# A transformer block kernel with its mixer and second attention put in a new order

## The chip, the core and the metric

The kernel runs on one NeuronCore of a Trainium2 chip. It has a matmul engine (TensorE, PE in the profile), a vector engine (VectorE, DVE), an activation engine (ScalarE, ACT), GpSimd (POOL), and queues for transfers (SP starts those of the weights). Each engine works through its own instructions in order, and they wait for one another by semaphores. Matmuls write to PSUM, eight banks of 128 x 512 floats. The metric is the device time of one launch in microseconds, lower is better.

## What is computed

The reference is a first block (sliding window attention, a gated unit with spatial mixing, two convolutional feed-forward nets) and a second block, all on 256 tokens of 1024 features in float32. The change is in the second block's mixer (a chunked state space scan in both directions, with a gate z) and its attention, and in one step of attention that the first block uses too.

```python
def ssd_mixer(z, xbc, dt_raw, conv_w, conv_b, dt_bias, a_log, d_skip, norm_w):
    xbc = jax.nn.silu(depthwise_conv_centred(xbc, conv_w, conv_b))     # 5 taps
    xs, Bm, Cm = jnp.split(xbc, (D_SSM, D_SSM + SSM_GROUPS * SSM_STATE), axis=-1)
    ...
    y_f = ssd_scan(X, dt[:, :, 0], A[0], Bm, Cm)
    y_b = flip(ssd_scan(flip(X), flip(dt[:, :, 1]), A[1], flip(Bm), flip(Cm)))
    y = y_f + y_b + X.astype(jnp.float32) * d_skip.astype(jnp.float32)[:, None]
    y = y.reshape(b, l, D_SSM)
    return rmsnorm(y * jax.nn.silu(z.astype(jnp.float32)), norm_w)

def ssd_scan(X, dt, A, B, C):
    ...
    A_cs = jnp.cumsum(dA, axis=-1)
    Lmat = jnp.exp(jnp.where(tri, A_cs[..., :, None] - A_cs[..., None, :], -jnp.inf))
    CB = jnp.einsum("bclgn,bcsgn->bgcls", Cc, Bc)
    Y_diag = jnp.einsum("bgrcls,bcsgrp->bclgrp", CB[:, :, None] * Lmat, Xd)
    states = jnp.einsum("bcsgn,bgrcs,bcsgrp->bcgrpn", Bc, decay_states, Xd)
    ...
    Y_off = jnp.einsum("bclgn,cbgrpn,bgrcl->bclgrp", Cc, prev, jnp.exp(A_cs))
    return (Y_diag + Y_off).reshape(b, l, h, p)

def window_attention(q, k, v, sink):
    s = jnp.einsum("bnqgrd,bnkgd->bgrnqk", qb, kb).astype(jnp.float32) * (Dh ** -0.5)
    s = jnp.where(valid, s - slopes * jnp.abs(dist).astype(jnp.float32), -jnp.inf)
    m = jnp.maximum(jnp.max(s, axis=-1, keepdims=True), sk)
    p = jnp.exp(s - m)
    probs = p / (jnp.sum(p, axis=-1, keepdims=True) + jnp.exp(sk - m))
    o = jnp.einsum("bgrnqk,bnkgd->bnqgrd", probs.astype(v.dtype), vb)

# second_block, once:
    proj = h @ w_in[i]
    z, xbc, dt_raw, q, k, v = jnp.split(proj, IN_OFFSETS, axis=-1)
    mix = jnp.concatenate([y_ssm.astype(x.dtype), y_attn.astype(x.dtype)], axis=-1) @ w_out[i]
```

## The kernel before

All weights come in 336 units of 128 x 1024 floats, in one fixed order, through a ring of six slots (`raw`). A unit is split in two halves for a threefold product with full precision: `hi_of` (L144, ACT) rounds it, `lo_of` (L149, DVE) takes the rest, and PE multiplies high by high, high by low and low by high. `features` (L166 to L168) makes 128 features of all 256 tokens from a unit, `tokens` 512 (or 256) features of the tokens with the activations held still, `accumulate` (L208) adds to the block's output in banks 0 to 3. A slot is loaded again when `lo_done` counts its unit, and converted again when `unit_used` does. Nothing plans at run time: each engine's function writes out its order by hand, and the order of units in memory is that of their use on PE.

The changed part of the program runs in this order:

- `mixer_in_*`: the value units, the step sizes `dt`, then twelve xbc units in the order 0 to 11 (0 to 7 are X, 8 and 9 are B, 10 and 11 are C), a query or key unit behind each of the first ten. DVE drains a product times the norm's `ROW` into `pad` (L1285), does the first tap (L1289) and four more (L1293); ACT does the silu (L1267), PE transposes, ACT moves the result (L1251). Query and key products are drained at L1303.
- `ssd_*`: four steps k (group k // 2, chunk k % 2) with four batches of four heads, one direction each. POOL builds the masked decays (`la`, L1421), PE sums them to segment sums (`diff`, L1436), ACT takes the exponential (L1501), DVE multiplies with step size and masked product C B (L1556, four heads each) and adds the two directions (L1560). PE multiplies with X (`diagonal`, L1457), with B for the state (`state`, L1466, which needs the weighted input of L1541) and with C (`off`, L1474). ACT scales the latter head by head (L1515), DVE adds up (L1524, L1528).
- `attn2_*`: eight gate units with a batch of scores (`scores`, L667) behind each pair, four heads to a batch, one bank a head. `maxima` adds the distance bias (L761) and reduces (L765), ACT takes exponentials (L720), `divide` normalises block 0 on DVE and `attn_pool` block 1 on POOL (both L742). `turn` transposes (L680), ACT copies (L725), `values` multiplies (L696), `high` and `low` write halves into slots 8 to 15 of `a_hi` and `a_lo`. Between these stand the gate (L1576, L1582), the norm of the mixer's output (L246 to L275), its transposition (`turn_pe`, L230), and its halves (L287, L292) into slots 0 to 7. `wo2` multiplies the sixteen units of w_out, mixer first; the last four are held back and done tile by tile.

The semaphores that the prediction follows are `biased` (a bank of scores may be overwritten), `qk` (a query or key tile is drained), `copied` and `scaled`.

## Time and profile before

| | us |
|---|---|
| median of three runs | 1147.14 |
| fastest, slowest run | 1144.91, 1149.0 |
| the profiled execution, own time | 1148.56 |
| its span, from first to last instruction | 1146.7 |
| mean granted clock of TensorE | 0.983 of 2.4 GHz |

The profile shows one execution. A line of kernel.py stands for a group of instructions; "idle before" is the time for which an engine had nothing to do ahead of one, with the instruction that released it. Matmuls follow each other before the first has left the array, so their pace is the distance of starts, not the duration shown. The granted clock is a mean over a stretch between the two levels of 1.2 GHz (0.5) and 2.4 GHz (1.0).

### The profile page before, as it was taken

How to read it: one execution, taken by the hardware profiler on the slowest of the kernel's cores; microseconds unless marked ns; L12 is line 12 of the kernel's file. 1: busy time of each engine (PE TensorE's matmuls, PEld its weight loads, DVE VectorE, ACT ScalarE, POOL GpSimd, SP SyncE). 2: the span in 40 equal slices, each digit the busy share in tenths (PEclk: the TensorE clock that was granted, in tenths of full speed). 3: DMA queues.
4: the chain of work that ended last, by engine and by line, in shares of the span. 5: the costliest groups of instructions: out<-in, count | busy, mean ns of one | idle time of the engine just before them, and what ended most of it. 6: DMA issues, size and time to landing. Idle time of an engine off the chain costs nothing.

```text
span 1146.7 us, 20585 instructions
## 1 busy us (share of the span) xinstructions
PE 1091.2 (95%) x7226; PEld 984.1 (86%) x7226; DVE 816.3 (71%) x1288; ACT 610.7 (53%) x1058; POOL 129.3 (11%) x139
## 2 busy tenths in 40 slices
PE   8989999999999999999999999897788898999997
PEld 7978999999788997779999998897666787999996
DVE  6758877776743567878777776999877557666664
ACT  6657444444756846656444446544347746444443
POOL 0230111111010012201111110101502200000000
PEclk9999999999999999999999999999899899999999
DMA  8254665655555655435655563554000273655541
GB/s 337 90 190 141 209 197 187 192 192 183 173 194 165 190 179 177 151 111 165 201 184 199 185 201 111 184 184 147 1 9 28 93 222 126 200 184 185 188 157 37
DMA packets 51382, 185.09 MB, mean 161 GB/s; under 512 B 5728, under 2 KB 6240, under 8 KB 51328
## 3 DMA queue, kind: packets, MB, share of 16 engines
q1 hardware_dynamic: 49248, 178.28, 47.2%
q0 software_dynamic: 1504, 5.44, 1.4%
q8 instruction: 35, 0.57, 0.2%
q10 hardware_dynamic: 576, 0.64, 0.2%
q14 instruction: 19, 0.16, 0.0%
HBM read 183.28 MB, written 1.05 MB: 161 GB/s over the span
## 4 chain that ended last, share of the span: by engine, by line
PE 85%; DVE 8%; ACT 4%; issue 2%; DMA 0%; DVEq 0%; SPq 0%; ACTq 0%
PE ps L208 26%; PE ps L166 17%; PE ps L167 17%; PE ps L168 17%; DVE w_lo L149 2%; DVE arena L1556 1%; PE ps L667 1%; PE ps L696 1%; DVE a_lo L389 1%; ACT a_hi L383 1%; ACT arena L720 1%; PE ps L680 1%; PE ps L1466 1%; PE ps L230 1%; PE ps L933 1%
## 5 line engine op out<-in xcount | busy, mean ns | idle before, releaser
L149 DVE TENSOR_TENSOR w_lo<-raw,w_hi 128x1024 fp32r<-128x1024 f32 x336 | 420.3, 1261 | 141.3 <-ACT w_hi L144 141.1
L144 ACT ACTIVATE w_hi<-raw 128x1024 fp32r<-128x1024 f32 x336 | 347.5, 1054 | 170.6 <-PE ps L168 104.0
L166 PE MATMUL ps<-a_hi,w_hi 128*128 128x256 f32 x1408 | 400.8, 285 | 4.6 <-DVE arena L354 3.0
L167 PE MATMUL ps<-a_lo,w_hi 128*128 128x256 f32 x1408 | 399.1, 283 | 0.0
L168 PE MATMUL ps<-a_hi,w_lo 128*128 128x256 f32 x1408 | 399.1, 283 | 0.0
L166 PEld LDWEIGHTS ps<-a_hi,w_hi 128*128 128x128 f32 x1408 | 270.6, 192 | 9.2 <-DVE arena L354 3.1
L167 PEld LDWEIGHTS ps<-a_lo,w_hi 128*128 128x128 f32 x1408 | 270.7, 192 | 2.5
L168 PEld LDWEIGHTS ps<-a_hi,w_lo 128*128 128x128 f32 x1408 | 270.6, 192 | 0.0
L208 PE MATMUL ps<-w_hi,a_hi 128*128 128x512 f32 x496 | 161.9, 400 | 8.2 <-DVE a_lo L1138 2.9
L208 PE MATMUL ps<-w_lo,a_hi 128*128 128x512 f32 x496 | 157.4, 390 | 0.0
L208 PE MATMUL ps<-w_hi,a_lo 128*128 128x512 f32 x496 | 157.3, 390 | 0.0
L208 PEld LDWEIGHTS ps<-w_lo,a_hi 128*128 128x128 f32 x496 | 93.2, 188 | 20.4
L208 PEld LDWEIGHTS ps<-w_hi,a_lo 128*128 128x128 f32 x496 | 93.1, 188 | 20.1
L208 PEld LDWEIGHTS ps<-w_hi,a_hi 128*128 128x128 f32 x496 | 86.3, 189 | 25.1 <-DVE w_lo L149 4.5
L546 POOL TENSOR_TENSOR arena<-arena 128x256 f32<-128x256 f32 x44 | 47.1, 1070 | 309.9 <-ACT arena L533 309.9
L533 ACT ACTIVATE arena<-arena 128x256 f32<-128x256 f32 x44 | 18.5, 420 | 101.7 <-DVE arena L573 101.7
L166 PE MATMUL ps<-w_hi,a_hi 128*128 128x512 f32 (+1 forms) x160 | 60.5, 378 | 0.6 <-DVE a_lo L389 0.6
L538 ACT ACTIVATE a_hi<-arena 128x256 fp32r<-128x256 f32 x44 | 18.4, 419 | 77.8 <-DVE arena L579 77.8
L167 PE MATMUL ps<-w_lo,a_hi 128*128 128x512 f32 (+1 forms) x160 | 59.0, 369 | 0.0
L168 PE MATMUL ps<-w_hi,a_lo 128*128 128x512 f32 (+1 forms) x160 | 58.9, 368 | 0.0
L573 DVE SCALAR_TENSOR_TENSOR arena<-pad,cols,arena 128x256 f32<-128x256 f32 x88 | 42.7, 485 | 10.2 <-DVE arena L569 0.3
L166 PEld LDWEIGHTS ps<-w_hi,a_hi 128*128 128x128 f32 x160 | 30.1, 188 | 8.5 <-issue 3.2
(184 smaller groups left out, 1071.4 us busy)
## 6 DMA issues: line engine op xcount, KB each, us to landing
raw<-in_w SPq DMA_DIRECT2D x336, 512.0 KB, 4.2
row<-in_rows POOLq DMA_DIRECT2D x7, 512.0 KB, 4.1
x<-in_x SPq DMA_DIRECT2D x2, 512.0 KB, 4.3
out<-x SPq DMA_DIRECT2D x4, 256.0 KB, 2.1
misc<-in_misc POOLq DMA_DIRECT2D x1, 512.0 KB, 6.0
arena<-in_ws POOLq DMA_DIRECT2D x1, 512.0 KB, 7.4
tab<-in_tables POOLq DMA_DIRECT2D x1, 320.0 KB, 4.8
tab<-in_tables POOLq DMA_DIRECT2D x1, 256.0 KB, 5.0
```

Source lines behind the costliest of these rows:

```text
L144: act.activation(w_hi[:, s, :], raw[:, s, :], ACT.Copy).then_inc(hi_done, 1)
L149: dve.tensor_tensor(w_lo[:, s, :], raw[:, s, :], w_hi[:, s, :].bitcast(F32), ALU.subtract).then_inc(lo_done, 1)
L166: pe.matmul(o, l_hi, r_hi, start=first, stop=False)
L167: pe.matmul(o, l_hi, r_lo, start=False, stop=False)
L168: return pe.matmul(o, l_lo, r_hi, start=False, stop=last)
L208: mm = pe.matmul(ps[:, 2 * tt + c, :], a[:, slot, t], b[:, s, c * 512:(c + 1) * 512], start=f, stop=z)
L230: mm = pe.transpose(turned(k, base)[:, tt * P:(tt + 1) * P], ybuf[:, tt, k * P:(k + 1) * P], ident)
L383: act.activation(a_hi[:, k, tile(tt)], spun(tt, k), ACT.Copy, scale=gain(g, k)).then_inc(u.next.hi, 1)
L533: act.activation(F_GL[:, b, :], F_CV[:, b, :], ACT.Gelu_apprx_tanh).then_inc(f.gelu, 1)
L538: act.activation(a_hi[:, f_slot(t), :], F_PR[:, b, :], ACT.Copy).then_inc(f.hi, 1)
L546: pool.tensor_tensor(F_GR[:, b, :], F_GL[:, b, :], ROW, ALU.mult).then_inc(f.scaled, 1)
L573: dve.scalar_tensor_tensor(F_CV[:, b, :], pad[:, b, k:k + SEQ], col(k), F_CV[:, b, :], ALU.mult, ALU.add).then_inc(f.conv, 1)
```

## The change

- **Order of units.** The B and C units come first (8, 10, 9, 11), then X. Behind them stand in `FILL` one key unit, four query units and the first four gate units; the last four gate units, k1 and q4 to q7 (`SCAN_UNITS`) are done by PE between steps of the scan and of attention. Gate products get banks of their own.
- **Convolution.** The first tap is done by ACT (`first_tap`), DVE does four.
- **Scan.** The decays are built by ACT (`segment_act`, four activations of 128 x 128 a batch) in place of POOL, eight of the sixteen batches within the mixer projections. A segment sum takes four heads and both directions in two accumulating matmuls with a mask held still (`diff`), so there are eight exponentials in place of sixteen. The two directions' weights are combined before the exponential's product: ACT scales the backward mask (`part_act`), DVE adds the forward one (`combined`) and multiplies once (`mixed`). C B products for both chunks are made in the projections. DVE scales the off-diagonal part (`scaled`) in one operation, and gates by quarters (`gate`).
- **Attention.** The bias and the row maximum of a head's block are one DVE instruction (`tensor_tensor_reduce`) with a read of the accumulator behind it, in both attentions; the queries are divided by the slope beforehand. The second attention's normalisation is done by DVE alone. Its output takes slots 0 to 7, the mixer's 8 to 15, and `wo2` starts with the mixer's.
- **POOL** multiplies X by the skip weight and loads row 6 behind the first gates.

```diff
-N_Z = N_MIX + XT + QT + KVT + 2
-N_WO2 = N_Z + KT
+N_SCAN = N_MIX + 2 + XT + 9
+N_WO2 = N_SCAN + 9
 N_MLP = N_WO2 + 2 * KT
 UNITS = N_MLP + 2 * MT
 assert UNITS % RING == 0
+X_ORDER = (8, 10, 9, 11, 0, 1, 2, 3, 4, 5, 6, 7)
+FILL = ("k0", "z0", "q0", "z1", "q1", None, "q2", "z2", None, "z3", "q3", None)
+SCAN_UNITS = ("z4", "z5", "z6", "z7", "k1", "q4", "q5", "q6", "q7")
...
@@ -758,19 +766,17 @@
             for r in range(REP):
                 h = REP * g + r
                 dve.wait_ge(q.scores, h + 1)
-                dve.scalar_tensor_tensor(A_S[:, g % 3, r, 0:width], dist, -SLOPE[h],
-                                         ps[:, r, 0:width], ALU.mult, ALU.add).then_inc(q.biased, 1)
+                for b in range(TT):
+                    w = slice(at[b], at[b] + P * len(seen[b]))
+                    ins = dve.tensor_tensor_reduce(A_S[:, g % 3, r, w], dist[:, w], ps[:, r, w], -SLOPE[h], LOWEST,
+                                                   ALU.add, ALU.max, stat(0)[:, b * REP + r:b * REP + r + 1])
+                ins.then_inc(q.biased, 1)
...
+    def segment_act(act, j, d):
+        act.wait_ge(d_sem.step, 13)
+        if LA_FREED[j]:
+            act.wait_ge(s_sem.diff, LA_FREED[j])
+        for h in range(4):
+            o = head_at(j, d) + h
+            ins = act.activation(la_of(j, d)[:, h * P:(h + 1) * P], (le, ge)[d], ACT.Copy, scale=dts[:, V_DA, o:o + 1])
+        ins.then_inc(s_sem.la, 1)
+    def part_act(act, j):
+        act.wait_ge(s_sem.cb_out, 2 * (j // 4) + 2)
+        if j >= 2:
+            act.wait_ge(s_sem.m, j - 1)
+        for h in range(4):
+            t = head_at(j, 1) + h
+            ins = act.activation(S_W[:, j % 2, h * P:(h + 1) * P], S_CB[:, j // 2, 1, :], ACT.Copy,
+                                 scale=dts[:, V_DT, t:t + 1])
+        ins.then_inc(s_sem.part, 1)
...
+            fill = FILL[i]
+            if fill == "z0":
+                pe.wait_ge(q.v, TT)
+            if fill and fill[0] == "z":
+                z_pe(pe, int(fill[1:]))
+            elif fill:
+                pe.wait_ge(q.qk, QUERIES.index(fill))
+                query_pe(pe, q, fill)
...
+        def first_tap(i):
+            c = C_XBC + 6 * X_ORDER[i]
+            act.wait_ge(x_sem.copied, i + 1)
+            if i >= 2:
+                act.wait_ge(x_sem.silu, i - 1)
+            act.activation(S_CV[:, i % 2, :], pad[:, i % 2, 0:SEQ], ACT.Identity, bias=cols[:, c + 5:c + 6],
+                           scale=cols[:, c:c + 1]).then_inc(x_sem.first, 1)
...
+                silu(i - 1)
+            first_tap(i)
+            if i == 0:
                 dt_act(act)
+            if i == 1:
+                dt_log_act(act)
                 act.preload_act_table(ACT.Silu)
-            act.wait_ge(x_sem.conv, 5 * j + 5)
...
+            c = C_XBC + 6 * X_ORDER[i]
+            b = i % 2
+            dve.wait_ge(unit_used, x_unit[i] + 1)
+            if i >= 2:
+                dve.wait_ge(x_sem.conv, 4 * i - 4)
+                dve.wait_ge(x_sem.first, i - 1)
+            dve.tensor_tensor(pad[:, b, 2:2 + SEQ], ps[:, x_bank(i), 0:SEQ], ROW, ALU.mult).then_inc(x_sem.copied, 1)
+            lo_to(dve, x_unit[i] + 5)
+            dve.wait_ge(x_sem.first, i + 1)
             for k in range(1, 5):
-                dve.wait_ge(x_sem.conv, 5 * j + k)
+                if k > 1:
+                    dve.wait_ge(x_sem.conv, 4 * i + k - 1)
                 dve.scalar_tensor_tensor(S_CV[:, b, :], pad[:, b, k:k + SEQ], cols[:, c + k:c + k + 1],
                                          S_CV[:, b, :], ALU.mult, ALU.add).then_inc(x_sem.conv, 1)
...
+    def scan_pool(pool):
+        for n in range(4):
+            if n % 2 == 0:
+                pool.wait_ge(x_sem.moved, 6 + 4 * (n // 2))
+            pool.tensor_tensor(eight(y_of(n)), eight(x_of(n)),
+                               heads_bc(misc[:, M_SKIP + 8 * (n // 2):M_SKIP + 8 * (n // 2) + 8], 8, DH),
+                               ALU.mult).then_inc(s_sem.skipped, 1)
...
+        def diff(j):
+            pe.wait_ge(s_sem.la, 2 * j + 2)
+            if j >= 2:
+                pe.wait_ge(s_sem.exp, j - 1)
+            for d in range(2):
+                mm = pe.matmul(ps[:, 4 + j % 2, :], (gt, lt)[d], la_of(j, d), start=d == 0, stop=d == 1)
...
+        diff(0)
+        diff(1)
+        scan_turn_pe(pe)
+        pe.wait_ge(z_sem.silu, 2)
+        pe.wait_ge(x_sem.moved, 9)
+        z_pe(pe, 4)
+        pe.wait_ge(x_sem.moved, 10)
+        state(0)
+        state(1)
+        diagonal(0)
+        diff(2)
+        pe.wait_ge(at2.qk, 5)
+        off(0)
+        pe.wait_ge(d_sem.decay, 1)
+        diagonal(1)
+        diff(3)
+        off(1)
+        diagonal(2)
+        z_pe(pe, 5)
+        diff(4)
+        state(2)
+        diagonal(3)
+        diff(5)
+        state(3)
+        z_pe(pe, 6)
+        diagonal(4)
+        diff(6)
+        off(2)
+        diagonal(5)
+        diff(7)
+        off(3)
+        z_pe(pe, 7)
+        diagonal(6)
         diagonal(7)
...
+        move_act(act, XT - 1)
+        decay_act(act)
+        exponential(0)
+        state_out(0)
+        exponential(1)
+        part_act(act, 1)
+        part_act(act, 2)
+        segment(4)
+        exponential(2)
+        state_out(1)
+        part_act(act, 3)
+        exponential(3)
+        part_act(act, 4)
+        segment(5)
+        exponential(4)
+        halves("z7")
+        state_out(2)
+        segment(6)
+        part_act(act, 5)
+        exponential(5)
+        halves("k1")
+        segment(7)
+        state_out(3)
+        part_act(act, 6)
+        exponential(6)
+        part_act(act, 7)
+        halves("q4")
+        exponential(7)
+        act.preload_act_table(ACT.Silu)
+        act.wait_ge(s_sem.diff, 8)
+        z_act(act, 1)
+        halves("q5")
+        act.preload_act_table(ACT.Sqrt)
...
+        def combined(j):
+            dve.wait_ge(s_sem.part, j + 1)
+            for h in range(4):
+                t = head_at(j, 0) + h
+                w = S_W[:, j % 2, h * P:(h + 1) * P]
+                ins = dve.scalar_tensor_tensor(w, S_CB[:, j // 2, 0, :], dts[:, V_DT, t:t + 1], w, ALU.mult, ALU.add)
+            ins.then_inc(s_sem.w, 1)
+        def mixed(j):
+            dve.wait_ge(s_sem.w, j + 1)
+            dve.wait_ge(s_sem.exp, j + 1)
+            dve.tensor_tensor(S_E[:, j % 2, :], S_E[:, j % 2, :], S_W[:, j % 2, :], ALU.mult).then_inc(s_sem.m, 1)
...
+            dve.tensor_tensor(eight(S_T[:, c, :]), eight(ps[:, OFF_BANK, :]),
+                              heads_bc(ex[:, 2 + c, 8 * g:8 * g + 8], 8, DH), ALU.mult).then_inc(s_sem.scaled, 1)
...
+        combined(0)
+        dve.wait_ge(x_sem.moved, 10)
+        dve.wait_ge(d_sem.decay, 1)
+        weighted(0)
+        mixed(0)
+        weighted(1)
+        halves("z5")
+        combined(1)
+        mixed(1)
+        combined(2)
+        mixed(2)
+        scaled(0)
+        combined(3)
+        weighted(2)
+        halves("z6")
+        mixed(3)
+        scaled(1)
+        total(0)
+        combined(4)
+        weighted(3)
+        mixed(4)
+        total(1)
+        skip(0)
+        halves("z7")
+        combined(5)
+        mixed(5)
+        gate(0)
+        skip(1)
+        scaled(2)
+        gate(1)
+        halves("k1")
+        combined(6)
+        mixed(6)
+        scaled(3)
+        total(2)
+        combined(7)
+        mixed(7)
+        halves("q4")
+        total(3)
+        skip(2)
+        skip(3)
+        gate(2)
+        gate(3)
...
+        pe.wait_ge(s_sem.t, 4)
+        pe.wait_ge(z_sem.silu, 4)
+        pe.wait_ge(at2.qk, 7)
+        both_scores(0)
+        both_scores(1)
+        query("q5", 7)
+        pe.wait_ge(s_sem.exp, 8)
+        turn_pe(pe, mix, tiles=range(4))
+        pe.wait_ge(at2.qk, 8)
+        both_scores(2)
+        query("q6", 7)
+        query("q7", 8)
+        pe.wait_ge(at2.qk, 10)
+        turn_pe(pe, mix, tiles=range(4, KT))
+        pe.wait_ge(mix.lo, KT * mix.n + 4)
         at.turn(0)
         at.turn(1)
-        z_pe(pe, 1, 3)
-        for h in range(0, HEADS, 2):
-            if h == MIX_TURN - 1:
-                pe.wait_ge(at2.biased, HEADS)
-                turn_pe(pe, mix, 0)
-            if h == 8:
-                pe.wait_ge(mix.lo, KT * (mix.n + 1))
...
+        both_scores(3)
+        at.turn(2)
+        at.turn(3)
+        pe.wait_ge(mix.lo, KT * (mix.n + 1))
+        at.values(0)
+        at.values(2)
+        pe.wait_ge(at2.biased, HEADS)
+        wo2(pe, 0)
+        wo2(pe, 1)
+        at.turn(4)
+        wo2(pe, 2)
+        at.turn(5)
+        wo2(pe, 3)
+        at.turn(6)
...
+        query_dve(dve, at2, "k1")
+        query_dve(dve, at2, "q4")
+        halves(-3)
         at.maxima(0)
-        lo_to(dve, N_Z + 7)
-        at.maxima(1)
-        at.divide(0)
-        at.maxima(2)
-        at.divide(1)
-        z_dve(dve)
         norm_dve(dve, mix, 8)
         scale_dve(dve, mix, 8, ybuf)
+        at.maxima(1)
+        query_dve(dve, at2, "q5")
+        halves(-2)
+        halves_dve(dve, mix, 6, tiles=range(4), slot=KT)
+        halves(-1)
+        divide(0)
+        query_dve(dve, at2, "q6")
+        query_dve(dve, at2, "q7")
+        halves_dve(dve, mix, 6, tiles=range(4, KT), slot=KT)
+        at.maxima(2)
+        halves(0)
         at.maxima(3)
+        halves(2)
+        divide(1)
+        halves(4)
+        divide(2)
+        halves(5)
         at.low(0)
-        at.divide(2)
-        lo_to(dve, N_WO2 + 1)
...
+            scan_pool(pool)
+            pool.wait_ge(z_sem.gated, 2)
             load_row(6)
-            ssd_pool(pool)
-            attn_pool(pool, at2, False)
```

VectorE (DVE) in the mixer projections, one xbc unit with its query unit (`pad` is the drained product, `w_lo` the low half of a unit), before:

```order
L149 TENSOR_TENSOR w_lo<-raw,w_hi 128x1024 [waits hi_done]
L1285 TENSOR_TENSOR pad<-ps,arena 128x256 [waits unit_used]
L1289 TENSOR_SCALAR arena<-pad,cols 128x256 [waits xbc_silu,xbc_copied]
L1293 SCALAR_TENSOR_TENSOR arena<-pad,cols,arena 128x256 [waits xbc_conv] x4
L149 TENSOR_TENSOR w_lo<-raw,w_hi 128x1024 [waits hi_done]
L1303 SCALAR_TENSOR_TENSOR arena<-ps,arena 128x256 [waits unit_used]
```

And now:

```order
L1293 SCALAR_TENSOR_TENSOR arena<-ps,cols,arena 128x256 [waits unit_used]
L1416 TENSOR_TENSOR pad<-ps,arena 128x256 [waits xbc_first,xbc_conv,unit_used]
L156 TENSOR_TENSOR w_lo<-raw,w_hi 128x1024 [waits hi_done]
L1422 SCALAR_TENSOR_TENSOR arena<-pad,cols,arena 128x256 [waits xbc_first]
L1422 SCALAR_TENSOR_TENSOR arena<-pad,cols,arena 128x256 [waits xbc_conv] x3
L156 TENSOR_TENSOR w_lo<-raw,w_hi 128x1024 [waits hi_done]
```

The first tap has left DVE (it waits for `xbc_first`), and a low half has moved between drain and taps.

TensorE (PE) in the scan, the second step, before:

```order
L1446 MATMUL ps<-arena 128x128 [waits ssd_cb_out]
L1436 MATMUL ps<-tab,arena 128x128 [waits ssd_exp,ssd_la]
L1436 MATMUL ps<-tab,arena 128x128 x3
L1436 MATMUL ps<-tab,arena 128x128 [waits ssd_exp,ssd_la]
L1436 MATMUL ps<-tab,arena 128x128 x3
L1466 MATMUL ps<-arena 128x512 [waits ssd_state_out,ssd_xdd]
```

And now, a stretch about as long:

```order
L1559 MATMUL ps<-arena,tab 128x512 [waits ssd_exp,ssd_la]
L1559 MATMUL ps<-arena,tab 128x512
L1579 MATMUL ps<-arena 128x512 [waits ssd_state_out,ssd_xdd]
L173 MATMUL ps<-w_hi,a_hi 128x512 [waits lo_done]
L174 MATMUL ps<-w_lo,a_hi 128x512
L175 MATMUL ps<-w_hi,a_lo 128x512
```

Segment sums (L1436, now L1559) are two long matmuls where eight short ones stood, and gate units (L173 to L175, twelve matmuls each) stand between the steps.

VectorE in the second attention, around the norm of the mixer's output (`stq` holds the statistics), before:

```order
L742 TENSOR_TENSOR arena<-arena,stq 128x4x256 [waits attn2_den]
L1582 TENSOR_TENSOR arena<-arena 128x1024 [waits z_silu]
L1582 TENSOR_TENSOR arena<-arena 128x1024
L259 TENSOR_SCALAR st<-st 128x2 [waits pre_sum]
L264 RECIPROCAL st<-st 128x2 [waits pre_root]
L275 TENSOR_SCALAR arena<-arena,st 128x512 [waits pre_inv]
L275 TENSOR_SCALAR arena<-arena,st 128x512 x3
L761 SCALAR_TENSOR_TENSOR arena<-tab,ps 128x512 [waits attn2_scores,attn2_exp,attn2_turned]
```

And now:

```order
L771 ISA arena,stq<-tab,ps 128x256
L771 ISA stq 128x1
L778 TENSOR_TENSOR stq<-stq,misc 128x8 [waits attn2_biased]
L780 TENSOR_SCALAR stq<-stq 128x8 [waits attn2_stat]
L781 TENSOR_TENSOR stq<-misc,stq 128x8
L266 TENSOR_SCALAR st<-st 128x2 [waits pre_sum]
L271 RECIPROCAL st<-st 128x2 [waits pre_root]
L282 TENSOR_SCALAR arena<-arena,st 128x512 [waits pre_inv]
L282 TENSOR_SCALAR arena<-arena,st 128x512 x3
L771 ISA arena,stq<-tab,ps 128x256 [waits attn2_scores]
```

The norm, which stood behind three batches of maxima, now stands between the first and the second, and a batch is eight pairs of a fused operation and a read (both L771).

## Rows read from the trace of the kernel before

**Rows 1.** The page, parts 1 and 5: busy time, share, instructions; one group.
```profile
PE 1091.2 (95%) x7226; PEld 984.1 (86%) x7226; DVE 816.3 (71%) x1288; ACT 610.7 (53%) x1058; POOL 129.3 (11%) x139
...
L149 DVE TENSOR_TENSOR w_lo<-raw,w_hi 128x1024 fp32r<-128x1024 f32 x336 | 420.3, 1261 | 141.3 <-ACT w_hi L144 141.1
```
**Rows 2.** Busy time by stretch: length, each engine's busy us, PEclk, DMA share, GB/s.
```profile
719.20:791.30 72.10, 69.07 (x562) 68.63 (x562) 67.42 (x118) 34.78 (x51) 4.05 (x2) 0.98 0.58 189
791.30:844.80 53.50, 37.36 (x216) 31.00 (x217) 47.61 (x101) 21.11 (x56) 20.89 (x18) 0.84 0.06 22
844.80:870.50 25.70, 25.70 (x134) 19.96 (x134) 19.63 (x31) 14.89 (x44) 2.93 (x1) 1.00 0.12 42
870.50:900.70 30.20, 20.90 (x150) 16.95 (x148) 20.68 (x39) 23.11 (x53) 5.87 (x2) 0.77 0.11 36
900.70:951.80 51.10, 50.91 (x280) 41.42 (x281) 26.91 (x29) 27.29 (x46) 2.94 (x1) 1.00 0.51 165
```
**Rows 3.** Waits of TensorE, 719 to 952 us: total, times, longest.
```profile
PE ps L1466 <- DVE arena L1541: 9.0, 3, 3.3
PE ps L680 <- ACT arena L725: 7.7, 4, 2.4
PE ps L1466 <- ACT arena L1501: 4.7, 1, 4.7
```
**Rows 4.** Timeline of TensorE: start, length; one feature unit, two gate units, scores, transposes.
```profile
788.13 0.37 PE L166 MATMUL ps<-a_hi,w_hi 128*128 128x256 f32 x1
...
790.98 0.28 PE L168 MATMUL ps<-a_hi,w_lo 128*128 128x256 f32 x1
...
844.80 0.48 PE L166 MATMUL ps<-w_hi,a_hi 128*128 128x512 f32 x1
...
850.45 2.00 PE L667 MATMUL ps<-arena 64*128 64x256 f32 x16
...
870.54 1.03 PE L680 MATMUL ps<-tab,arena 128*128 128x128 f32 x8
```
**Rows 5.** The same in the scan: two segment sums, an off-diagonal matmul and its successor.
```profile
793.02 1.95 PE L1436 MATMUL ps<-tab,arena 128*128 128x128 f32 x16
...
804.82 1.02 PE L1474 MATMUL ps<-arena 128*128 128x512 f32 x2
805.68 1.00 PE L1457 MATMUL ps<-arena 128*128 128x64 f32 x8
```
**Rows 6.** Timeline of VectorE in the scan; GpSimd's group there (busy, mean ns, idle).
```profile
824.26 2.19 DVE L1556 SCALAR_TENSOR_TENSOR arena<-arena,dts 128x128 f32<-128x128 f32 x8
...
829.87 3.75 DVE L1556 SCALAR_TENSOR_TENSOR arena<-arena,dts 128x128 f32<-128x128 f32 x8
...
L1421 POOL TENSOR_TENSOR arena<-tab,dts 128x512 f32<-128x512 f32 x16 | 20.7, 1303 | 96.6 <-PE ps L1436 71.6 <-DVE dts L1388 25.0
```
**Rows 7.** Timeline of ScalarE: six 128x128 activations; a table load, what follows.
```profile
382.09 2.43 ACT L1037 ACTIVATE arena<-arena,lns 128x128 f32<-128x128 f32 x6 [0.43 <-DVE lns L1114]
...
863.75 1.28 ACT L715 ACT_TABLE_LOAD   x1
865.04 0.21 ACT L715 ACTIVATE stq<-stq 128x8 f32<-128x8 f32 x1
```
**Rows 8.** Timeline of VectorE: query drain, one batch of maxima, normalisation, low halves.
```profile
786.24 0.42 DVE L1303 SCALAR_TENSOR_TENSOR arena<-ps,arena 128x256 f32<-128x256 f32 x1
786.63 1.23 DVE L149 TENSOR_TENSOR w_lo<-raw,w_hi 128x1024 fp32r<-128x1024 f32 x1
...
859.27 2.48 DVE L761 SCALAR_TENSOR_TENSOR arena<-tab,ps 128x512 f32<-128x512 f32 x4
861.78 2.35 DVE L765 TENSOR_REDUCE stq<-arena 128x4 f32<-128x1024 f32 x2
...
864.95 1.22 DVE L742 TENSOR_TENSOR arena<-arena,stq 128x1024 f32<-128x1024 f32 x1
...
895.64 1.70 DVE L292 SCALAR_TENSOR_TENSOR a_lo<-ps,cols,a_hi 128x256 fp32r<-128x256 f32 x4
```

579 lines of the change are left out of this document (296 added, 283 removed).

## The prediction

> **What bounds the kernel now.** The page comes first: TensorE (PE) is busy for 1091.2 of 1146.7 us [rows 1], so nearly all that any order of work can win is TensorE's idle time and the time that it spends at its lower clock. The changed code runs from 719.2 us, where the first mixer unit starts, to 951.8 us, where the last output projection ends. The table by stretches [rows 2] cuts this into five: mixer projections (72.1 us), scan (53.5), gate units and first scores (25.7), attention and turning the mixer's output (30.2), output projections (51.1). PE's idle time is length less busy time: 3.0, 16.1, 0, 9.3 and 0.2 us. The granted clock is 0.84 in the scan and 0.77 in the attention stretch, 0.98 to 1.00 elsewhere. A mean c between the levels of 1.2 and 2.4 GHz means 2(1-c) of the stretch at 1.2, which is 17.1 us of the scan and 13.9 us of attention. Of these PE was busy about 70% and lost half of that: 6.0 + 4.8 = 10.8 us. The last four stretches together (160.5 us) are then 25.6 us of idle, 10.8 us of low clock and 124.1 us of work at full clock. Who is waited for [rows 3]: in the scan the state matmul waits 9.0 us for VectorE (DVE) and 4.7 us for ScalarE (ACT), in attention the transposes wait 7.7 us for ACT's copies. These are latencies in a chain, with nothing else queued on PE; that is what the new order fills.
>
> **Mixer projections.** PE has one feature unit fewer. A unit is 24 matmuls, the first starting at 788.13 and the last at 790.98, so 2.9 us [rows 4]. Four of the others become token units, 2.83 each (two between 844.80 and 850.45 [rows 4]), -0.3 in all. The four 128x128 products come in from the scan; sixteen records, eight such matmuls, last 1.95 us [rows 5], so 0.24 each, +1.0. Two units' transposes leave, -0.5. Together -2.7 us. The first tap (twelve instructions) moves from DVE to ACT. DVE had 67.4 of 72.1 us busy and loses about 7 (twelve taps, five query drains, one conversion; +four masks), so it stays behind PE. ACT had 34.8 busy and gets eight segment groups of four 128x128 activations. The nearest row is six such in 2.43 us, with two pointer operands where these have one [rows 7], so at most 0.4 each; I take 0.31, since the same line with one operand less should lie below, and keep 0.4 as the upper end. That is 10 us, with first taps and first gates about 18: some 55 of 69 us, hidden. The start has two more table loads than before (exp/ln and silu alternate). A load lasts 1.28 us, and the activation behind it starts at once, at 865.04 [rows 7], so 2.6 us, of which DVE's lead over PE hides most: +0.5. Net **-2.2 us**.
>
> [...]
>
> **Work from the scan to the end of the projections**, at full clock. Out: four gate units, -11.3. In: five query and key units, +14.5. Segment sums: 64 small matmuls (1.95 us per eight, 15.6 in all) become sixteen 128x512; one of those takes 0.86 us from start to the next start when warm (804.82 to 805.68 [rows 5]), 13.8, so -1.8. Products out, -1.0; last transposes in, +0.5. 124.1 becomes 125.0 us.
>
> **Waits that the new order leaves.** I walked the four queues from the end of the mixer projections with durations of rows.
> - Scan. DVE's products take 2.19 us for eight while GpSimd is idle and 3.75 us while it builds masks beside them [rows 6]; those GpSimd operations (1.3 us each, sixteen [rows 6]) are gone, so four cost 1.1. Exponentials, masks and segment groups on ACT take about 36 us, DVE about 30, PE 45 in this part. PE is last in most steps; it waits some 0.7 us for the silu in front of the last transposes and 0.95 for the second weighted input. With small ones 2.0 us instead of 16.1.
> - The first scores wait for the last query's drain behind four gating operations: 0.5.
> - The second scores wait for the maxima of the first batch. Before, a batch is four 128x512 biases in 2.48 and two reductions in 2.35 us [rows 8]. The fused form is not in this trace: eight main operations and eight reads of one column. A 128x256 with a PSUM source takes 0.39 from start to the next start (786.24 to 786.63), a 128x512 takes 0.62; the difference says 0.23 per 256 columns and 0.16 fixed [rows 8]. So 0.39 + 0.16 = 0.55 us, 4.4 a batch instead of 4.83. Low end 0.39 (read hidden), high end 0.84 (two full passes, each 0.42). DVE starts them after one low half (1.2 [rows 1]) and, at 0.5 each, takes 4.0; PE has 2.0 us of first scores and, once four fused operations are through, 1.0 of second ones [rows 4]: 1.2 + 4.0 - 3.0 = 2.2.
> - The third scores wait for the drain of q5, which now stands behind the whole second batch of maxima, itself behind the norm and four scalings: some 3.0 + 4.0 + 0.8 after the first batch ends. PE covers with a pair of scores (1.0), q5 (2.9) and eight transposes (1.0): 2.7 to 2.9, taken 2.7. The last two queries' drains: 0.4.
> - The fourth scores wait for maxima(2), behind four low halves (1.70 us [rows 8]) that follow ACT's high halves of tiles just transposed. The halves end 2.6 after PE's transposes and four fused operations 2.0 later; PE covers with two heads' transposes alone (1.0 [rows 4]): 3.6, then the other four less a pair of scores, 1.0; together 4.6, the largest. The first output unit waits for maxima(3), which ends 5.6 after maxima(2) (0.4 + 1.2 + 4.0); PE has scores, transposes and values for 4.0: 1.6. DVE also takes over GpSimd's normalisation, a second 1.22 us per batch [rows 8], behind these.
> - The tail is dense; held units start only when the last attention half is there, which now ends directly in front of them: 1.3.
>
> These make 15.3 us. I add 1.2, since the walk had 0.5 us per fused operation. Low clock: waits in the head of attention are as long as those behind which clock 0.77 stands now, so about the loss of that stretch, 4.5. Hand-overs between engines that the walk leaves out: 2.5. Sum 125.0 + 15.3 + 1.2 + 4.5 + 2.5 = 148.5 us against 160.5: **-12.0 us**.
>
> [...]
>
> The first attention (20 to 110 us) has the same fused maxima, 384 columns wide; about 0. Loads of rows are issued later by GpSimd (row 6 after the first gates), needed only at the very end, 0.
>
> **Sum.** The profiled execution took 1148.56 us (span 1146.7), 1.4 above the median of 1147.14. 1148.6 - 2.2 - 12.0 = **1134.4**, rounded 1134; from the median it would be 1133.
>
> **Rivals.**
> A, the order is as good as the bare walk: no low clock, no hand-overs, fused 0.5. Then 1134 - 8 = 1126. For it: gaps get covers throughout the scan. Against it: four waits within 35 us in attention.
> B, ScalarE sets the scan's pace: 128x128 activations at 0.4 us without overlap add 0.09 x 60 = 5.4 us there, most of it late on PE, or the attention head runs at the low clock nearly throughout. Then about 1141.
> C, the fused maxima cost about what the rest gains. Each 0.1 us more per pair is 0.8 a batch; all four batches of the second attention release PE directly, and I count half of the four of the first. So 4.8 us per 0.1; the gain is gone at 0.55 + 0.29 = 0.84, the high end. Between 0.76 and 0.9 the time is 1144 to 1151; 1148.
> D, slower: the same mechanism beyond 0.9 us, where a fused operation makes its passes one after the other with a drain between. At 1.0 it gives 1134 + 21.6 = 1156. For it: no row shows the operation. Against it: the 128x256 rows of DVE stand at 0.42.
>
> **How the numbers follow.** Forecast (1130 to 1138) 0.45, A (1120 to 1130) 0.20, B 0.17, C 0.10, D 0.08. The range 1122 to 1150 takes in A but its best part, B and C, and leaves out most of D: about 0.85. About 0.3%, 3.4 us, is what a measurement of this kernel can tell from no change: faster is below 1143.7, 0.45 + 0.20 + 0.17 = 0.82; C is the same, 0.10; D slower, 0.08.
>
> **What would show it.** Mixer stretch 69 to 70.5 us, PE idle about 3. Scan up to the last early query 48 to 52 us, clock above 0.95, PE idle below 4, where 0.84 and 16 stand now. Head of attention, some 36 to 40 us, with PE waiting on the fused line, the longest in front of the fourth scores. The pair of fused operation and read at 0.55 us. Last transposes to last unit 58 to 60 us. Wrong if ACT is the engine waited for in the scan (B), if the pair is above 0.8 (C, D), or if PE waits in the mixer for the conv drains because ACT's first tap comes late, which I price at nothing beside the start; without that cover it would be up to 0.6 us for each of twelve steps.

## The result, and the profile of the changed kernel

The changed kernel takes 1117.68 us (median; 1116.21 to 1119.16), the kernel before 1147.2 us: a ratio of 0.9744 with an interval of 0.9732 to 0.9757, 29.5 us less. I forecast 1134 and a range down to 1122. The direction was right, the forecast gain of 13 us was less than half of what came, and the time lies below the range.

Part 1 of the changed kernel's page, which answers to the first line of [rows 1]:

```profile
PE 1077.4 (97%) x7130; PEld 964.4 (86%) x7130; DVE 782.0 (70%) x1330; ACT 631.1 (57%) x1126; POOL 96.8 (9%) x119
```

The table by stretches, to be held against [rows 2]: mixer projections; scan with its gate units and two queries; head of the attention up to the values of the first batch; output projections with the rest of attention. Columns are as there.

```profile
718.40:784.83 66.43, 64.95 (x497) 62.48 (x498) 61.52 (x106) 50.75 (x95) 2.23 (x2) 1.00 0.58 194
784.83:832.48 47.65, 45.45 (x212) 30.96 (x211) 31.85 (x73) 37.91 (x95) 2.64 (x3) 1.00 0.12 41
832.48:862.40 29.92, 23.85 (x186) 19.91 (x186) 24.71 (x91) 19.54 (x54) 0.00 (x0) 0.94 0.21 71
862.40:920.83 58.43, 56.53 (x346) 45.49 (x347) 34.57 (x49) 33.74 (x70) 0.00 (x0) 1.00 0.47 153
```

The whole changed part, from the first mixer unit to the transposes in front of the last output unit, fell from 231.98 to 202.43 us. For later use the same part is cut at four places that both kernels have (first unit; first operation of the scan; first scores; last transposes), which gives three stretches:

```profile
719.18:792.72 73.54, 69.08 (x562) 68.68 (x563) 68.82 (x120) 36.22 (x53) 4.05 (x2) 0.98 0.58 187
792.72:850.45 57.73, 43.01 (x240) 35.38 (x241) 48.12 (x102) 21.37 (x57) 20.89 (x18) 0.85 0.05 19
850.45:951.16 100.71, 91.22 (x532) 73.27 (x531) 64.69 (x93) 63.59 (x135) 11.73 (x4) 0.93 0.33 105
```

Those three are of before; the changed kernel has 66.43, 47.65 and, for the third,

```profile
832.48:920.83 88.35, 80.38 (x530) 65.40 (x531) 59.28 (x139) 53.28 (x123) 0.00 (x0) 0.98 0.38 126
```

TensorE's idle time in it is length less busy time: 28.7 us before, 11.7 now, so 17.0 us less. Its busy time fell by 12.5 us, from 203.3 to 190.8. The forecast's count of matmuls gives 1.8 us of that (-2.7 and +0.9); the other 10.7 us are the lower clock, which has nearly gone: 0.98, 0.85 and 0.93 became 1.00, 1.00 and 0.98. Some 1.5 us of it belong to the execution that was profiled before: in the traces of four kernels below whose third stretch has the code of before (`b_row_first`, `b_row_turn2`, `b_weighted`, `b_order`) that stretch takes 99.2 to 99.4 us in place of 100.71, with the same idle time within 0.3 us.

What TensorE waits for now, from 718 to 920 us (total, times, longest), in place of [rows 3]:

```profile
PE ps L675 <- DVE stq L771: 3.6, 3, 2.7
PE ps L675 <- DVE arena L1293: 1.9, 2, 1.2
PE ps L1579 <- DVE arena L1693: 1.5, 2, 0.9
PE ps L215 <- DVE a_lo L797: 1.4, 1, 1.4
PE ps L1306 <- ACT arena L1374: 0.8, 1, 0.8
PE ps L173 <- DVE arena L361: 0.7, 1, 0.7
```

The fused maxima on VectorE's timeline in the trace of the changed kernel (start, length), the two blocks of the first head of a batch; what stood in its place is in [rows 8]:

```profile
833.65 0.42 DVE L771 CUSTOM_DVE_ANT_0 arena<-tab,ps 128x256 f32<-128x256 f32 x1 [0.18 <-PE ps L675]
834.00 0.08 DVE L771 DVE_READ_ACCUMULATOR2_ANT stq<- 128x1 f32 x1
834.00 0.41 DVE L771 CUSTOM_DVE_ANT_0 arena<-tab,ps 128x256 f32<-128x256 f32 x1
834.34 0.08 DVE L771 DVE_READ_ACCUMULATOR2_ANT stq<- 128x1 f32 x1
```

The read of the accumulator starts together with the next main operation, both at 834.00. A pair costs 0.34 us from start to start (eight times from 833.65 to 836.39), a batch of eight 2.8 us where the old one took 4.83. The forecast had 0.55 and 4.4.

### The profile page after: what moved, and what is told of

The parts are those of the page before. It is cut to its first block, busy times and chain, and to the rows that moved or that the text cites. A ratio compares the mean times of both kernels' runs of the same rounds, so it can differ in the third digit from the quotient of the medians.

```text
span 1116.0 us, 20509 instructions
## 1 busy us (share of the span) xinstructions
PE 1077.4 (97%) x7130; PEld 964.4 (86%) x7130; DVE 782.0 (70%) x1330; ACT 631.1 (57%) x1126; POOL 96.8 (9%) x119
## 4 chain that ended last, share of the span: by engine, by line
PE 88%; DVE 6%; ACT 3%; issue 2%; DMA 1%; DVEq 0%; SPq 0%; ACTq 0%
PE ps L215 28%; PE ps L173 18%; PE ps L175 18%; PE ps L174 18%; DVE w_lo L156 2%; PE ps L1559 1%; PE ps L675 1%; DVE a_lo L396 1%; ACT a_hi L390 1%; PE ps L704 1%; PE ps L688 1%; DVE arena L771 1%; PE ps L1570 1%; PE ps L939 1%; DMA x<-in_x 1%
## 5 line engine op out<-in xcount | busy, mean ns | idle before, releaser
L173 PE MATMUL ps<-a_hi,w_hi 128*128 128x256 f32 x1408 | 400.0, 284 | 2.2 <-DVE a_lo L396 1.4
L175 PE MATMUL ps<-a_hi,w_lo 128*128 128x256 f32 x1408 | 398.4, 283 | 0.0
L173 PEld LDWEIGHTS ps<-a_hi,w_hi 128*128 128x128 f32 x1408 | 269.8, 192 | 7.7 <-issue 3.6
L175 PEld LDWEIGHTS ps<-a_hi,w_lo 128*128 128x128 f32 x1408 | 269.9, 192 | 0.0
L173 PE MATMUL ps<-w_hi,a_hi 128*128 128x512 f32 (+1 forms) x160 | 61.2, 383 | 0.6 <-DVE a_lo L396 0.6
L175 PE MATMUL ps<-w_hi,a_lo 128*128 128x512 f32 (+1 forms) x160 | 59.0, 369 | 0.0
L580 DVE SCALAR_TENSOR_TENSOR arena<-pad,cols,arena 128x256 f32<-128x256 f32 x88 | 42.7, 485 | 10.2 <-DVE arena L576 0.3
L173 PEld LDWEIGHTS ps<-w_hi,a_hi 128*128 128x128 f32 x160 | 30.2, 188 | 7.7 <-issue 2.7
```

The costliest lines, as they stand in the source:

```text
L173: pe.matmul(o, l_hi, r_hi, start=first, stop=False)
L175: return pe.matmul(o, l_lo, r_hi, start=False, stop=last)
L580: dve.scalar_tensor_tensor(F_CV[:, b, :], pad[:, b, k:k + SEQ], col(k), F_CV[:, b, :], ALU.mult, ALU.add).then_inc(f.conv, 1)
```

## Experiments

Sixteen kernels were run. Each is compared with one of two: the kernel before (1147.1 to 1147.4 us in the groups of runs) or the changed one (1117.7, measured in the first group alone, so that differences from it are between groups). The brackets behind a time hold its ratio to the kernel before in its own group and the 95% interval of that. The stretches are cut at the same four places. A kernel's trace shows one execution: the scan of before, 57.73 us long, takes 59.44 in the trace of `b_fused`, which does not touch it, so one or two microseconds of a stretch can be chance in kernels of before. In those of the changed order a stretch that was left alone differs by less than 0.1 us between most traces.

### The fused maxima, undone and alone

`a_unfused`, in the changed kernel:

```diff
-                for b in range(TT):
-                    w = slice(at[b], at[b] + P * len(seen[b]))
-                    ins = dve.tensor_tensor_reduce(A_S[:, g % 3, r, w], dist[:, w], ps[:, r, w], -SLOPE[h], LOWEST,
-                                                   ALU.add, ALU.max, stat(0)[:, b * REP + r:b * REP + r + 1])
-                ins.then_inc(q.biased, 1)
+                dve.scalar_tensor_tensor(A_S[:, g % 3, r, 0:width], dist, -SLOPE[h],
+                                         ps[:, r, 0:width], ALU.mult, ALU.add).then_inc(q.biased, 1)
...
+            for b in range(TT):
+                dve.tensor_reduce(stat(0)[:, b * REP:(b + 1) * REP],
+                                  A_S[:, g % 3, :, at[b]:at[b] + P * len(seen[b])],
+                                  AX.X, ALU.max).then_inc(q.stat, 1)
```

> The changed kernel (1117.7 us) with the bias and the row maximum as two operations again in both attentions (four 128x512 biases and two reductions a batch), the queries no longer divided by the slope. In the changed trace a batch of the fused form takes 2.8 us on VectorE, before it took 4.83. Theory F (the fused form carries part of what the forecast missed, since TensorE waits for VectorE in the head of the second attention): the third scores wait behind two batches and the fourth behind one more, so 3 x 2.0 us less some cover, +4 to +7 us, 1122 to 1125, with the waits of the scores line growing from 5.5 to about 10 us. Rival (other work covers it, the waits there are set by ScalarE and the norm): +0 to +2, 1118 to 1120.

Measured: 1125.84 us (0.9819, 0.9795 to 0.9843), 8.2 us more. The first two stretches are as they were (66.42, 47.58), so all of it, and nothing of the first attention, is in the third, which its table by stretches gives as

```profile
832.23:928.76 96.53, 82.96 (x531) 66.80 (x532) 67.03 (x99) 53.25 (x123) 0.00 (x0) 0.95 0.36 115
```

TensorE's two largest waits in it:

```profile
PE ps L675 <- DVE arena L1295: 5.8, 2, 5.2
PE ps L675 <- DVE arena L769: 3.0, 2, 2.5
```

The longest, 5.2 us, is in front of the third scores, for the drain of q5 (L1295 here), which stands behind two batches of maxima. TensorE is 5.6 us more idle than in the changed kernel and 2.6 us longer busy with the same matmuls, since the clock fell to 0.95. Theory F holds, and was still low: 8.2 us is above its range.

`b_fused` is the same edit the other way, in the kernel before.

> The kernel before (1147.1 us) with the fused maxima alone, in both attentions, and the queries divided by the slope. Theory F says that the fused form pays only where TensorE waits for it. Before, gate units cover the maxima and the transposes wait for ScalarE's copies, so -0.5 to -2 us, 1145 to 1147. Rival (the fused form is worth the same everywhere, 2.0 us for each of eight batches): -8 us or more, 1139 or less.

Measured: 1147.64 us (1.0002, 0.9988 to 1.0016): nothing. In the old order TensorE nowhere waits for the maxima, with gate units between the scores, and it waits for ScalarE's copies afterwards (7.8 us, 7.7 in [rows 3]). The same operation is worth 8 us in one order and nothing in the other.

### The pair's price

`a_pair_dear`, in the changed kernel, second attention only:

```diff
                 dve.wait_ge(q.scores, h + 1)
+                if not first:
+                    if r >= 2:
+                        dve.wait_ge(q.biased, h - 1)
+                    dve.tensor_scalar(pad[:, r % 2, 2:2 + SEQ], dist[:, 0:SEQ], 1.0, None, ALU.mult)
```

> The changed kernel with one copy of 256 columns more for each head in the second attention's maxima, into a buffer that nobody reads, so that a pair of fused operation and read costs about 0.54 us in place of 0.34, what the forecast took. Theory F (this one price carries most of the forecast's waits in the head of attention, its low clock too): the batch becomes 1.6 us longer, three batches stand in the chain, the clock of the stretch falls, +5 to +8 us, 1123 to 1126. Rival (the waits were sized wrong for other reasons, cover that the walk did not see): +1 to +3 us.

The dose came out smaller than meant. The copy takes 0.21 us from start to start, so a head costs 0.89 us instead of 0.68, a pair 0.45, and a batch 0.84 us more. VectorE's timeline in this kernel:

```profile
833.87 0.29 DVE L772 TENSOR_SCALAR pad<-tab 128x256 f32<-128x256 f32 x1
834.08 0.41 DVE L775 CUSTOM_DVE_ANT_0 arena<-tab,ps 128x256 f32<-128x256 f32 x1
```

Measured: 1121.86 us (0.978, 0.9762 to 0.9798), 4.2 us more. The third stretch in the table:

```profile
831.81:925.61 93.80, 83.26 (x531) 67.46 (x532) 62.52 (x155) 53.26 (x123) 0.00 (x0) 0.95 0.36 118
```

It is 5.45 us longer: 2.6 us of idle time and 2.9 us of busy time at the lower clock. So 0.84 us a batch costs 4.2 us in all, five times as much, and 2.0 us a batch costs 8.2, four times. The forecast's pair was 0.21 us too dear, 1.7 us a batch, which lies between the two doses; at four to five times that, an estimated 7 us of its error are this one price.

### The start of the mixer projections

TensorE waits 3.0 us there for the copy of the norm's row in the kernel before, which the forecast counted nowhere. `b_row_first`, in the kernel before:

```diff
-            lo_to(dve, x_unit(j) + 5)
             if j == 0:
                 row_dve(dve, 4, 2)
                 dt_before()
+            lo_to(dve, x_unit(j) + 5)
```

> The kernel before with one edit at the start of the mixer projections: VectorE copies the norm's row and starts the step sizes before it makes the low halves of the first units, not behind them. In the trace of before TensorE waits 3.0 us for that copy and then runs about 3 us of matmuls at the lower clock; in the changed one the wait is 0.7 and no low clock follows. Theory S (the missed 3.5 us of the mixer stretch are this place alone): -3 to -4.5 us, 1142.6 to 1144.1. Rival (the low halves that now come later make TensorE wait in turn, and the stretch gained by another part, the order of units or the tap): 0 to -1 us.

Measured: 1147.62 us (1.0005, 0.9991 to 1.0019). The wait went where it was meant to go, and another one as long came up in front of the first transposes (waits from 719 to 794 us):

```profile
PE ps L1215 <- ACT arena L1267: 2.9, 2, 2.2
PE ps L166 <- DVE arena L354: 0.7, 1, 0.7
```

Theory S falls: the place alone is worth nothing. The transposes wait for the first unit's silu (L1267), and ScalarE comes to that late: it stands idle for 3.0 us before the logarithm of the step sizes (L1348), whose input VectorE makes behind its taps, and then loads a table.

```profile
730.67 0.26 ACT L1348 ACTIVATE dts<-dts 128x64 f32<-128x64 f32 x1 [2.97 <-DVE dts L1376]
730.95 1.28 ACT L1263 ACT_TABLE_LOAD   x1
732.24 0.42 ACT L1267 ACTIVATE arena<-arena 128x256 f32<-128x256 f32 x1
```

The changed kernel does the first silu before that logarithm, and it also puts the transposes of a unit two units behind it; only the latter is tested here. `b_row_turn2` adds that:

```diff
-            if 1 <= j < XT - 1:
-                turn(j - 1)
+            if j >= 2:
+                turn(j - 2)
```

> The kernel before with two edits in the mixer projections: the row is copied before the low halves (as in the run that did that alone, where the 3.0 us wait became 0.7 and 2.9 us of waiting for the silu came in front of the first transposes), and the transposes of unit j stand behind unit j+2, not j+1, as in the changed kernel. Theory S2 (the start needs both: the row early, and two units between a drain and its transposes): the 2.9 us go too, the stretch falls from 73.5 to about 70 us and the time by 3 to 4 us, 1143 to 1144.5. Rival (the backlog of VectorE at the start comes out at yet another wait): no change.

Measured: 1144.94 us (0.9981, 0.997 to 0.9992), 2.3 us less; the stretch fell from 73.54 to 70.91 us at a clock of 1.00, and no wait of that length is left in it but one of 2.6 us at its end, for the last move in front of the scan. S2 holds in kind, with 2.3 instead of 3 to 4 us. The wait in front of the scan was 1.5 us before; less that wait, the stretch fell from 72.1 to 68.3 us, by 3.8, and 1.1 of it came back there. In the changed kernel the wait at that place is 0.8 us; what shortens it was not tested.

`a_tap_dve` undoes the tap in the changed kernel:

```diff
-            first_tap(i)
...
+            dve.tensor_scalar(S_CV[:, b, :], pad[:, b, 0:SEQ], cols[:, c:c + 1], cols[:, c + 5:c + 6],
+                              ALU.mult, ALU.add).then_inc(x_sem.first, 1)
```

> The changed kernel with the first tap back on VectorE (0.41 us, twelve times), nothing else moved. VectorE is busy 61.5 of the 66.4 us of the mixer projections there, and twelve taps are 4.9 us. Theory (VectorE has that much slack, as the prediction priced the move at nothing): +0 to +1.5 us, and the stretch stays under 68 us. Rival (the tap on ScalarE is what lets VectorE keep up now that the units are fewer): VectorE fills the stretch, 66.4 us plus waits, +2 to +5 us, 1120 to 1123.

Measured: 1119.66 us (0.9762, 0.9738 to 0.9786), 2.0 us more. The mixer stretch is 0.65 us longer, 67.08, with VectorE 65.0 busy, and TensorE waits 0.5 us for VectorE in front of the scan; the scan is 0.6 and the third stretch 0.5 us longer, with 0.2 us of idle time in each. The stretch stayed under 68 us, as the theory has it, but the time is above its range: VectorE had slack, though not as much as the 4.9 us of the taps.

### The scan: cover, or less work?

The forecast put the scan's gain down to gate units that cover the chain. `a_z_late` takes two of four covers away, in the changed kernel:

```diff
         diagonal(2)
-        z_pe(pe, 5)
...
         state(3)
-        z_pe(pe, 6)
...
         off(3)
+        z_pe(pe, 5)
+        z_pe(pe, 6)
         z_pe(pe, 7)
```

> The changed kernel with the gate units z5 and z6 taken out from between the scan's steps and done with z7 behind the last off-diagonal product. The same work and the same bytes. Theory C (gate units cover the latencies of the chain diff, exponential, product, diagonal): ScalarE is busy 38 of the 47.7 us of this part and must finish the exponentials before the late gates start, so TensorE waits 4 to 8 us for it or for VectorE, partly at the lower clock, 1122 to 1127. Rival (the shorter chains, fewer exponentials and no masks from GpSimd, removed the waits, and the covers are not needed): +0 to +2 us.

Measured: 1117.79 us (0.9748, 0.973 to 0.9767), a scan of 47.56 us at a clock of 1.00. Nothing: in front of the fifth segment sum and of the fifth diagonal product there is no latency to cover. Theory C falls for these two. `a_z_all` moves z4 there as well, which stands ahead of the first state.

> The changed kernel with all four late gate units behind the last off-diagonal product, so that no weights are multiplied between the scan's steps. Theory K (with ScalarE at 38 and VectorE at 32 of 47.7 us, the chain would now be seen: z4 covers the exponential's table load and the first weighted input, 2 to 3 us, and z7 alone hides nothing while ScalarE works): +2 to +5 us, 1120 to 1123. Rival (the chain is short enough without any cover): +0 to +1.

Measured: 1124.41 us (0.9801, 0.9779 to 0.9822), 6.7 us more. TensorE's largest wait from 784 to 838 us:

```profile
PE ps L1579 <- DVE arena L1693: 4.3, 2, 3.4
```

and the stretch in the table:

```profile
784.46:837.79 53.33, 48.38 (x213) 32.85 (x211) 31.90 (x73) 37.55 (x95) 2.64 (x3) 0.94 0.11 38
```

So of the three gate units that were moved one is a cover, z4 in front of the first state, and it is worth more than K expected: 2.75 us more idle time and again 2.9 us more busy time, at a clock of 0.94. z7 kept its place in both kernels, so what it covers was not tested.

`a_decay_pool` gives the decays back to GpSimd, in sixteen operations of 128x512, in the changed order:

```diff
-                segment_act(act, (i - 3) // 2, (i - 3) % 2)
-        segment(4) ... segment(7)
+            pool.tensor_tensor(la_of(j, d).rearrange("p (h t) -> p h t", h=4), mask,
+                               heads_bc(dts[:, V_DA, o:o + 4], 4, P), ALU.mult).then_inc(s_sem.la, 1)
```

> The changed kernel with the sixteen decay groups built by GpSimd again (one 128x512 operation of about 1.3 us each in place of four 128x128 on ScalarE of 1.27 us together), eight of them within the mixer projections as now. Theory P (GpSimd beside VectorE costs more than the move): in the trace of before eight products of VectorE took 2.19 us alone and 3.75 us beside it. Now 8 groups fall into the mixer's stretch, where VectorE is busy 61 of 66 us, so +1 to +4 us, 1119 to 1122, with VectorE's operations longer where GpSimd runs. Rival (ScalarE is the late engine in the scan, so relieving it of 20 us helps): -1 to -3 us.

Measured: 1122.88 us (0.9792, 0.9774 to 0.9811), 5.2 us more; mixer 67.43, scan 51.11 us. ScalarE's relief brought nothing. In the scan TensorE waits 2.5 us for the first weighted input, in place of 0.7, and is busy for 1.65 us more, at a clock of 0.97. Four products on VectorE's timeline in this kernel, with GpSimd's work from 787.11 to 793.45 beside them:

```profile
787.59 3.96 DVE L1709 SCALAR_TENSOR_TENSOR arena<-arena,dts 128x128 f32<-128x128 f32 x4 [0.23 <-ACT arena L1241]
```

and the same four in the changed kernel, where GpSimd stands still at that time:

```profile
787.33 1.14 DVE L1702 SCALAR_TENSOR_TENSOR arena<-arena,dts 128x128 f32<-128x128 f32 x4 [0.23 <-ACT arena L1241]
```

Theory P holds in kind, VectorE's operations are longer where GpSimd runs; its amount and place do not: 5.2 us is above its range, and most of the loss is in the scan (3.5 us), not in the mixer's stretch (1.0). Beside GpSimd's work a product took 0.99 us (3.96 for four), and 0.29 (1.14 for four) without it.

How far does order alone go, with the operations of before? `b_weighted` moves one step in the kernel before:

```diff
-        for k in range(4):
+        def weighted(k):
             g, c = k // 2, k % 2
...
+        weighted(0)
+        for k in range(4):
+            g, c = k // 2, k % 2
...
+                if k < 3 and q == 0:
+                    weighted(k + 1)
```

> The kernel before with the weighted input of the next scan step made by VectorE behind the first pair of a step's products, not behind the second. The state matmuls of steps 2 to 4 wait 9.0 us for it there. Theory L (the wait is a latency of the written order, which a better order alone removes): -4 to -8 us, 1139 to 1143. Theory V (VectorE itself is full, 47.6 of 53.5 us, partly slowed by GpSimd, so the wait comes back in front of the diagonal products or the next state): 0 to -2 us, 1145 to 1147. The run with two gate units taken out of the changed scan, which cost nothing, speaks for V: there the engines' own work in the scan became less.

Measured: 1144.05 us (0.9973, 0.9961 to 0.9984), 3.4 us less, and a scan of 53.52 in place of 57.73 us. The 9.0 us of waits of the state matmul [rows 3] are gone; from 791 to 845 us these have come (1.1 us of the first stood there before):

```profile
PE ps L1457 <- DVE arena L1564: 4.7, 2, 3.1
PE ps L1457 <- DVE arena L1524: 2.3, 1, 2.3
```

Both theories have a part: TensorE's idle time in the scan fell by 2.9 us, not by 9.0, since most of it came back at the next thing that VectorE makes. `b_order` has all three edits of order.

> The kernel before with the three edits of order together: row first, transposes two units later, weighted input behind the first pair. Alone the first two gave 2.2 and the third 3.4 us. Additive: 5.7 us, 1141.5. Theory V (the rest of the scan's gain needs less work on VectorE and fewer exponentials): no more than that. Rival (the waits share a cause, and more goes once both are away): 8 us or more.

Measured: 1140.67 us (0.9957, 0.9941 to 0.9972), 4.9 us less by the ratio and 6.6 by the medians. That agrees with additive gains (5.7). Its scan stands at 53.15 us with TensorE 12.8 us idle in it, the changed one at 47.65 with 2.2, though that holds four gate units and two query or key units where the other holds two gate units. What separates the two, beside z4, is the scan's work: products without GpSimd beside them, eight exponentials in place of sixteen, combined weights. Which of the last two gives how much was not taken apart.

### A better version

In the changed kernel the longest wait left, 2.7 us, is for the third maxima, while VectorE stands 1.6 us behind ScalarE's high halves. `a_max_first`:

```diff
+        at.maxima(2)
         halves_dve(dve, mix, 6, tiles=range(4, KT), slot=KT)
-        at.maxima(2)
```

> The changed kernel with the third batch of maxima in front of the second four low halves of the mixer's output on VectorE, where that engine waits 1.6 us for ScalarE's high halves in the changed trace. The scores of the fourth batch wait 2.7 us for these maxima there. Theory: they start about 3 us earlier, the wait falls to 0 to 0.7 us, and the low halves come 1.4 us later, for which values wait at most 1 us: -1 to -2.5 us, 1115 to 1117. Rival (what follows waits for ScalarE's copies anyway, so the gain is given back): 0.

Measured: 1114.95 us (0.9719, 0.9702 to 0.9737), 2.7 us less, a little past the upper end of the theory; the two intervals overlap by 0.0005, and the third stretch is 85.93 us, 2.4 shorter (0.8 us of idle time, 1.6 of busy time). ScalarE's copies are waited for in turn (2.2 us), and the table load in front of the scan costs ScalarE 1.28 us on the chain. `a_max_exp` loads the table earlier, in an idle gap:

```diff
+        act.preload_act_table(ACT.Exp)
         move_act(act, XT - 1)
         decay_act(act)
```

> The changed kernel with the third maxima in front of the second low halves (1114.95 alone) and the exponential's table loaded in front of the last move of the scan's start, where ScalarE has 0.8 us free, so that the 1.28 us load no longer stands ahead of the decays. TensorE waits 0.7 us for the first weighted input: -0.5 to -0.9 us against that run, 1114. If another wait takes its place (the second weighted input waits for the first state): 0.

Measured: 1115.98 us (0.9723, 0.9702 to 0.9744): no gain, and the scan grew from 47.65 to 49.61 us. Counted from the start of the scan the decays did come 0.9 us earlier, but with that VectorE's weighted input fell beside GpSimd's two products with the skip weight (789.22 to 791.27). The timeline here, with GpSimd's line ahead of VectorE's two:

```profile
789.22 2.05 POOL L1546 TENSOR_TENSOR arena<-arena,misc 128x512 f32<-128x512 f32 x2 [13.89 <-ACT arena L1358]
789.36 0.93 DVE L1689 TENSOR_TENSOR decayed<-dts,ex 128x8 f32<-128x8 f32 x1 [1.32 <-ACT ex L1483]
790.32 1.49 DVE L1694 TENSOR_TENSOR arena<-arena,decayed 128x512 f32<-128x512 f32 x1
```

and in the changed kernel, where GpSimd ends at 791.19:

```profile
790.70 0.51 DVE L1688 TENSOR_TENSOR decayed<-dts,ex 128x8 f32<-128x8 f32 x1 [2.23 <-ACT ex L1483]
791.25 0.69 DVE L1693 TENSOR_TENSOR arena<-arena,decayed 128x512 f32<-128x512 f32 x1
```

TensorE's wait for it became 0.99 instead of 0.69 us, and from 795 to 805 us the granted clock was 0.88, where it had been 1.00. `a_best` moves part of ScalarE's exponentials as well:

```diff
+        at.exponentials(1, [2, 3])
         halves_act(act, mix, 6, tiles=range(4, KT), slot=KT)
         halves(2)
-        at.exponentials(1, [2, 3])
```

> The same two edits, and the last two heads' exponentials of the second batch in front of the second high halves on ScalarE, which waits 3.0 us for TensorE's transposes there. In the run with the maxima alone the transposes of the first batch wait 2.2 us for ScalarE's copies, which stand behind these exponentials: -1 to -2 us more, 1112 to 1113.5. Rival (the divisions by VectorE or the high halves come late in turn): 0.

Measured: 1115.72 us (0.9719, 0.9697 to 0.9741), above the theory's range and no different from the last. Its third stretch is 84.74 us, 1.2 less, its scan is again 49.61. `a_max_act` keeps both orders and drops the early load.

> The changed kernel with the third maxima in front of the second low halves and the second half of batch 1's exponentials in front of the second high halves, without the early table load, which cost 2 us of scan (49.6 us against 47.7, at a mean clock of 0.97). The attention part took 84.7 us with both edits and the scan takes 47.7 without the load: 1113 to 1114.

Measured: 1113.91 us (0.9717, 0.9701 to 0.9734), with 66.43, 47.66 and 84.73 us, and a mean clock of 1.0 over the profiled execution: 3.8 us less than the changed kernel by the medians, though the two intervals just touch. It has the lowest median here; `a_max_first` is within what the runs can tell. `a_max_act_q5` drains q5 within the second batch, behind its third head:

```diff
-        at.maxima(1)
-        query_dve(dve, at2, "q5")
+        at.maxima(1, lambda: query_dve(dve, at2, "q5"))
```

> The same with the drain of q5 after the third head of the second batch of maxima, not behind the batch. TensorE waits 1.24 us for it in front of the third scores. The drain is done by about 841.6 where it was 842.7: -0.7 to -1.2 us, 1112 to 1113.3, if the last maxima, 0.5 us later, do not take the place of the wait; else 0.

Measured: 1114.75 us (0.9718, 0.9702 to 0.9734). The 1.2 us of waiting are gone, but the stretch fell by 0.25 us only, which the runs can't tell from nothing; TensorE waits 0.4 us for a low half instead.

## Why the prediction was wrong in size

The sum was 1134.4, the profiled execution of the changed kernel lies 30.7 us of span below that of before, where 14.2 were forecast: 16.5 more. (By the medians it is 29.5, since the profiled execution of before is 1.4 us above its median.) The step that failed is the forecast of TensorE's waits in the head of attention: the fused pair was priced at 0.55 us and measured 0.34, and low clock was added on top of waits that this had made too long. Beside it two terms were wrong, the start of the mixer projections and the hand-overs. By the forecast's own steps:

- **Mixer projections**, forecast -2.2. Right on matmuls: 69.1 us busy less 1.4 at the low clock (0.98 over 72.1 us) against 64.95 is -2.7, as forecast. Right on ScalarE: four 128x128 activations take 1.27 us, 0.32 each. Wrong on the start: I added 0.5 for table loads and subtracted nothing for the 3.0 us idle time and the lower clock behind it, though the 3.0 us stood in the same table as the idle time of the stretch. In the kernel before, the row's place and the distance of the transposes together take 3.8 us out of the stretch less the wait at its end, and 2.3 us off the time; that they do the same in the changed kernel was not tested. From the first unit to the scan, less that wait before, it is -5.7 us, so 3.5 us of the miss.
- **Work from the scan to the end**, forecast 125.0: length (136.0) less idle time and low clock is 124.4. Right.
- **Waits**, forecast 15.3 and 1.2: measured 10.2. The places were nearly all right, and the longest stood in front of the fourth scores, as said (2.7 for 4.6). The second scores waited 0.9 for 2.2, the third 1.2 for 2.7, and the first output unit, forecast at 1.6, did not wait for the maxima at all. What failed is the price of the pair, 0.55 for 0.34, outside both of its ends. 0.16 of the 0.21 is the read, priced as an operation of its own; it lasts 0.08 us and starts together with the next one (834.00). The forecast had that case as its low end, but summed with 0.55; by its own slope of 4.8 us for 0.1 the low end would have given 1126.7. The other 0.05 is the main operation, for which the low end took 0.39, the distance of starts behind L1303 [rows 8]: of nine such distances in the trace of before with no idle time in them, seven are 0.38 or 0.39 and two 0.33 and 0.34 (732.60 to 732.93), so that row was a fair one, and no row showed the fused operation itself. The fixed part also made a batch 4.4 us against 4.83, a change of less than half a microsecond; it changed by 2.0.
- **Low clock**, forecast 4.5: measured 1.4 (0.94 over 29.9 us with TensorE busy 80% of it). `a_pair_dear` and `a_z_all` show it coming with longer waits, about as many microseconds as these (2.9 each), so it went with the waits; the proportion is not fixed, as the last section shows.
- **Hand-overs**, forecast 2.5: none apart. The waits that the profile names after the start of the scan add up to 10.0 of the 10.2 us of idle time.
- **Before the first mixer unit and behind the end**: 1.2 us, not forecast. The start of the mixer varied from 717.7 to 720.0 us between profiles, so this is not put down to the fused maxima; `a_unfused` has it at 718.2.

From the scan on the forecast was 148.5 and the measured length 136.0, 12.5 less. Together 3.5 + 12.5 + 1.2 less 0.6, since the forecast counted to 951.8 and the length ends at the transposes, 951.16 before, is 16.6, and 16.5 without rounding. Of the signs named in advance, mixer (66.4 us for 69 to 70.5) and head of attention (29.9 for 36 to 40) fell below; the scan (47.65 us for 48 to 52, at a clock of 1.00 with 2.2 idle) and the last part (58.4) came about as said. Rival A, the bare walk, was the nearest (1126), and was still above by the start and the pair. Of the reasons given, one was wrong in part though its number was not: z5 and z6 cover nothing, z4 does, and z7 was not tested. That the shorter chain does the rest is argued: the runs show its part for GpSimd (`a_decay_pool`), not for the fewer exponentials and the combined weights. C and D, a dear fused operation, had their slope about right in the sum, 4.8 us for 0.8 us a batch, but put 1.6 of it on the first attention, where `a_unfused` shows none, and 3.2 on the second, where 0.84 us cost 4.2. Their condition did not occur.

## What to carry to other kernels

Give an operation that the trace does not show a range, and take both ends of it through the sum with their slope: in this chain of four batches one microsecond a batch was worth four to five. Margins for clock and hand-overs on top of a walk made of start-to-start times (4.5 and 2.5 us here) measured 1.4 and none apart. And before a transfer of work to an earlier time, look for what GpSimd does at that time: VectorE can lose more beside it than the earlier start gives (in `a_max_exp` 1.2 us, with 0.93 and 1.49 in place of 0.51 and 0.69, for a start 0.9 us earlier).

## What the runs showed of the hardware

- The read of the accumulator behind a fused add and maximum has a duration of 0.08 us, and the next main operation starts with it, 0.34 us after the last, for 128x256. Other operations of that shape from PSUM, without a read, stand 0.33 to 0.39 us from the next start.
- Longer waits of TensorE went with more busy time at the lower clock, in no fixed proportion. Against the changed kernel `a_z_all` has 2.75 us more idle time and 2.9 more busy time in its scan (one wait of 3.4 us in place of 0.7, clock 0.94), `a_pair_dear` 2.6 and 2.9 in the third stretch, `a_unfused` 5.6 and 2.6, and `a_max_first` 0.8 and 1.6 less. In the changed kernel, with waits of 0.7 and 0.85 us at the start of the scan, the clock stayed at 1.00; in `a_max_exp`, with 0.99 and 0.85, it was 0.88 in the 10 us behind, and the busy time of the scan 1.65 us longer.
- VectorE beside GpSimd: four 128x128 products 3.96 us in place of 1.14; one 128x512 product 1.49 in place of 0.69.
- A table load of ScalarE lasts 1.28 us, and its next activation follows at once: in the changed trace the load at 789.08 is followed by an activation at 790.38, in `a_max_exp` the one at 787.46 by one at 788.75.
